# Moving the gate-weight loads, the modulation buffers and the expert-gate broadcasts in a transformer layer with a mixture of experts

## The edit

The `mod2` chunks get two buffers of their own in `XR`, where the first norm's modulation vectors lay, instead of ring slots. `wb` and the two gate-B weights are loaded, in program order, before the attention units of the half instead of after. The gate broadcasts of a stage leave `up_stage` and become `cb_stage`, called one stage ahead, between `up_stage` and `down_stage`; both experts use the two banks of one PSUM pair instead of the first bank of each pair.

```diff
+        wsx = [XR[:, i * 2048:(i + 1) * 2048].bitcast(BF16).rearrange("p (k n) -> p k n", n=512) for i in range(2)]
+
         def mod2_load(n):
-            _m2[n] = load_slot(wada_d[:, 2048 + n * 512:2048 + (n + 1) * 512].rearrange("(k p) n -> p k n", p=128))
+            i = n % 2
+            gdma(wsx[i], wada_d[:, 2048 + n * 512:2048 + (n + 1) * 512].rearrange("(k p) n -> p k n", p=128), [], [("wsx", i)], ("wsx", i))
 
         def mod2_chunk(n):
-            si_ = _m2[n]
+            i = n % 2
...
-                    lst.append((psm[:, col:col + 1], wsl[si_][:, k, j * 128:(j + 1) * 128], scb1[:, k:k + 1], k == 0, k == 7))
-            S.op("pe", mmgroup(lst), reads=[("ws", si_), "scb1"], writes=[("ps", 7)])
+                    lst.append((psm[:, col:col + 1], wsx[i][:, k, j * 128:(j + 1) * 128], scb1[:, k:k + 1], k == 0, k == 7))
+            S.op("pe", mmgroup(lst), reads=[("wsx", i), "scb1"], writes=[("ps", 7)])
...
             if half == 0:
+                S.alias([("wsx", 0), ("wsx", 1)], [("m1", c_, n_) for c_ in range(2) for n_ in range(4)] + [("A1", 0), ("A1", 1), "mod1b", "mod1c"])
                 mod2_load(0); mod2_load(1)
+            sb_ = load_slot(wb_d.rearrange("(k p) n -> p k n", p=128), wide=True)
+            sg_D = [load_slot(win_src(O_GB0)), load_slot(win_src(O_GB1))]
             NU = len(units)
...
-            sb_ = load_slot(wb_d.rearrange("(k p) n -> p k n", p=128), wide=True)
             wb_v = ER[:, sb_ * 4096:(sb_ + 1) * 4096].rearrange("p (k n) -> p k n", n=1024)
-            sg = [load_slot(win_src(O_GB0)), load_slot(win_src(O_GB1))]
+            sg = sg_D
...
             for el in range(2):
                 ex = 2 * g + el
-                ub = UPB[up_i[0]]; up_i[0] ^= 1
-                S.op("pe", mmgroup([(ps[ub[0]][:, tt * 128:(tt + 1) * 128], combb[:, c * 4 + tt, ex:ex + 1].to_broadcast([128, 128]), identb[:], True, True)
-                                    for tt in range(4)]), reads=["combb", "identb"], writes=[("ps", ub[0])])
-                S.op("act", lambda e, ub=ub, bi=bi, el=el: e.activation(out=cbs[bi][:, el, :], in_=ps[ub[0]][:], func=AF.Copy),
-                     reads=[("ps", ub[0])], writes=[("cbs", bi)] if el == 0 else [("cbs2", bi)])
-            for el in range(2):
-                ex = 2 * g + el
...
+        def cb_stage(sidx):
+            g, c = divmod(sidx, 4)
+            bi = sidx % 2
+            ub = UPB[up_i[0]]; up_i[0] ^= 1
+            for el in range(2):
+                ex = 2 * g + el
+                S.op("pe", mmgroup([(ps[ub[el]][:, tt * 128:(tt + 1) * 128], combb[:, c * 4 + tt, ex:ex + 1].to_broadcast([128, 128]), identb[:], True, True)
+                                    for tt in range(4)]), reads=["combb", "identb"], writes=[("ps", ub[el])])
+                S.op("act", lambda e, ub=ub, bi=bi, el=el: e.activation(out=cbs[bi][:, el, :], in_=ps[ub[el]][:], func=AF.Copy),
+                     reads=[("ps", ub[el])], writes=[("cbs", bi)] if el == 0 else [("cbs2", bi)])
...
+        cb_stage(0)
         up_stage(0)
+        cb_stage(1)
         for sidx in range(1, NS):
             up_stage(sidx)
+            if sidx + 1 < NS:
+                cb_stage(sidx + 1)
             down_stage(sidx - 1)
```

More of the change, by code:

```diff
@@ L679, in build_program @@
             if half == 0:
-                S.alias([("x1", t) for t in range(8)], [("m1", c, n) for c in range(2) for n in range(4)] + [("A1", 0), ("A1", 1), ("xs", 0), ("xs", 1), ("xs", 2), "xn", "scb", "mod1b", "mod1c"])
+                S.alias([("x1", t) for t in range(8)], [("m1", c, n) for c in range(2) for n in range(4)] + [("A1", 0), ("A1", 1), ("xs", 0), ("xs", 1), ("xs", 2), "xn", "scb", "mod1b", "mod1c", ("wsx", 0), ("wsx", 1)])
             else:
```

## What the kernel has to compute

```python
# per sample: x (2048, 1024), ctx (256, 1024), c (1024)
mod = silu(c) @ w_ada + b_ada                 # 6 x 1024: sh1, sc1, g1, sh2, sc2, g2
h = rmsnorm(x) * (1 + sc1) + sh1
b, cg, xin, q, k, v, ga, gb = split(h @ w_in)
ya = short_conv_branch(b, cg, xin) @ w_a      # 3-tap gated convolution
yb = window_attention(q, k, v, k_ctx, v_ctx, sink) @ w_b
x = x + g1 * ((sigmoid(ga) * ya + sigmoid(gb) * yb) @ w_o)
h = rmsnorm(x) * (1 + sc2) + sh2
combine = hierarchical_top2(h)                # (2048, 32) gates, two experts per token
y = 0
for e in range(32):                           # every expert is computed for every token
    a, u = split(h @ w_up[e])                 # 2 x 256
    y = y + combine[:, e:e+1] * ((silu(a) * u) @ w_down[e])
out = rmsnorm(x + g2 * y) * final_g
```

## The kernel as it stood

| what | value |
|---|---|
| time, median of 2 runs | 2355.22 us (2352.46 to 2357.98) |
| profiled execution: its own time, its span | 2354.17 us, 2352.6 us |
| TensorE matmul busy | 2007.0 us, 85% of the span |
| VectorE, ScalarE, GpSimd busy | 44%, 21%, 7% |
| chain that ended last, by engine | PE 81%, DMA 7%, issue 4%, ACT 4%, DVE 3% |
| granted TensorE clock, 1200 to 2100 us (expert loop) | 1.00 |
| granted TensorE clock, 300 to 500 us and 600 to 800 us (attention, gates) | 0.74; 0.73 and 0.74 |
| 1 MB weight load, issue to landing, median | `wada` 8.6 us, `win` 11.8 us, `wb` 11.9 us |

### Profiler output for the unedited kernel

One profiled execution on the slowest core, in us unless ns is written; L12 is line 12 of the kernel. 1 busy time (PEld: TensorE's weight loads), 2 busy tenths in 40 slices (PEclk: granted clock), 3 DMA queues, 4 the chain that ended last, 5 costly groups with the idle time before them and its releaser, 6 DMA issues.

```text
span 2352.6 us, 31055 instructions; the slowest of 8 cores (2332.2 to 2352.6 us)
## 1 busy us (share of the span) xinstructions
PE 2007.0 (85%) x10350; PEld 975.3 (41%) x10520; DVE 1038.9 (44%) x1719; ACT 497.9 (21%) x931; POOL 157.1 (7%) x173
## 2 busy tenths in 40 slices
PE   2359978889885868999999999999999999999975
PEld 1235335434342354444444444444444444444432
DVE  1442532345322474444444444444444444444445
ACT  0421117221171242111111111111111111111123
POOL 1000006000050010000000000000000000000000
PEclk9569985899957858999999999999999999999998
DMA  9533257353205260123123123123123123123002
GB/s 161 134 114 57 36 72 109 54 90 54 36 2 126 36 108 10 19 42 49 19 41 49 19 42 50 18 41 49 19 41 50 19 40 50 19 40 51 1 36 108
DMA packets 92231, 124.20 MB, mean 53 GB/s; under 512 B 5808, under 2 KB 74672, under 8 KB 91824
## 3 DMA queue, kind: packets, MB, share of 16 engines
q0 software_dynamic: 83152, 92.72, 25.9%
q1 hardware_dynamic: 8928, 29.49, 3.7%
HBM read 206.51 MB, written 8.39 MB: 91 GB/s over the span
## 4 chain that ended last, share of the span: by engine, by line
PE 81%; DMA 7%; issue 4%; ACT 4%; DVE 3%; POOL 0%; ACTq 0%; DVEq 0%; POOLq 0%; SPq 0%
PE ps L263 79%; DMA s_ER<-win 3%; PE ps L334 2%; DMA s_ER<-wada 2%; ACT s_MT L819 2%; DMA s_ER<-wo 1%; DMA s_XR<-x 1%; ACT s_OV L588 1%; DVE s_XR L325 0%; ACT s_HT L337 0%; DVE s_XR L877 0%; ACT s_OV L352 0%; DVE s_ER L507 0%; DVE s_OV L498 0%; DVE s_OV L501 0%
## 5 line engine op out<-in xcount | busy, mean ns | idle before, releaser
L263 PE MATMUL ps<-s_HT,s_ER 128*128 128x512 bf16 x5369 | 1212.6, 383 | 122.6 <-ACT s_MT L819 76.1
L263 PEld LDWEIGHTS ps<-s_HT,s_ER 128*128 128x128 bf16 x5520 | 539.8, 99 | 765.2 <-issue 143.4
L263 PE MATMUL ps<-s_ER,s_MT 128*128 128x512 bf16 x2293 | 515.3, 383 | 29.5 <-DMA s_ER<-wo 19.4
L832 DVE TENSOR_TENSOR s_MT<-ps,s_MT 128x512 bf16<-128x512 f32 x256 | 177.0, 691 | 658.8 <-PE ps L263 654.1
L855 DVE TENSOR_TENSOR s_XR<-ps,s_XR 128x512 f32<-128x512 f32 x512 | 346.8, 689 | 68.1 <-PE ps L263 36.6
L263 PEld LDWEIGHTS ps<-s_ER,s_MT 128*128 128x128 bf16 x2304 | 226.9, 99 | 307.6 <-issue 41.0
L831 ACT ACTIVATE s_MT<-ps 128x512 bf16<-128x512 f32 x256 | 152.9, 597 | 658.1 <-PE ps L263 635.6
L819 ACT ACTIVATE s_MT<-ps 128x512 bf16<-128x512 f32 x128 | 69.5, 594 | 496.0 <-PE ps L263 496.0
L263 PE MATMUL ps<-s_ER,s_XR 64*128 64x256 bf16 (+1 forms) x375 | 72.5, 398 | 64.1 <-DMA s_ER<-wada 42.9
L834 DVE TENSOR_TENSOR s_MT<-s_MT 128x512 bf16<-128x512 bf16 x256 | 109.0, 426 | 26.9 <-DVE s_MT L832 0.5
L334 PE MATMUL ps<-s_identf,s_XR 128*128 128x128 f32 x144 | 34.9, 424 | 65.1 <-DVE s_stat L363 58.9
(11 more groups left out here) (123 smaller groups left out, 856.2 us busy)
## 6 DMA issues: line engine op xcount, KB each, us to landing
s_ER<-wup POOLq DMA_DIRECT2D x32, 1024.0 KB, 10.4
s_ER<-win POOLq DMA_DIRECT2D x19, 1024.0 KB, 11.8
s_XR<-x SPq DMA_DIRECT2D x32, 512.0 KB, 8.3
s_ER<-wdn POOLq DMA_DIRECT2D x32, 512.0 KB, 11.9
s_ER<-wada POOLq DMA_DIRECT2D x12, 1024.0 KB, 8.6
out<-s_XR SPq DMA_DIRECT2D x16, 512.0 KB, 2.6
s_ER<-wo POOLq DMA_DIRECT2D x4, 1024.0 KB, 11.7
s_XR<-bada SPq DMA_DIRECT2D x2, 1024.0 KB, 17.9
```

The source lines that it names most:

```text
L263: ins = e.matmul(o, lhsT=l, rhs=r, start=s0, stop=s1)
L832: S.op("dve", lambda e, ub=ub, si_=si_: e.tensor_tensor(out=t2b[si_], in0=ps[ub[1]][:], in1=sab[si_], op=ALU.mult), reads=[("ps", ub[1]), ...
```

## On the chip

The kernel now needs 4.1% less time.

| | before | after |
|---|---|---|
| median time | 2354.09 us | 2261.53 us |
| ratio of the times, 95% interval | | 0.9589 [0.9578, 0.9601] |
| profiled execution, span of the slowest core | 2352.6 us (core 0) | 2254.5 us (core 3) |
| TensorE matmul busy, share of the span | 85% | 89% |
| chain that ended last, PE / DMA / ACT | 81% / 7% / 4% | 85% / 6% / 2% |

Some executions, here and in the experiments, were disturbed and are in the medians but not in the ratios, from which savings in run time are worked out: the change takes 97 us off 2354.

What follows compares the result with a forecast made beforehand. The prediction took TensorE to bound the kernel where the change acts, its waits being latency an earlier start can hide. 58 + 10 + 35 - 3 = 100 us off gave 2255 us, range 2236 to 2285.

Steps and rivals of the forecast that it cites:

- Stage gaps: Expert loop: TensorE's ordinary waits for the gate copies, about 62 times 0.94, or 58 us, should vanish.
- The reason given for it: Expert loop: broadcasts issued one stage ahead, before about 7 us of down-projection, into a PSUM pair the following matmuls don't take.
- The last two stages: End of expert loop: copies queue behind the final norm on ScalarE; 10 of the remaining 18 us counted as gained.
- Gate weights: Mixer: weight transfers moved ahead of attention cost nothing; 30 us of plain idle, up to 44 by the chain; 35 taken.
- The waits for the query weights: Mixer: the two Q loads, about 20 of TensorE's 36.7 us wait for projection weights, stay.
- Modulation chunks: Mixer: the chunks lose a buffer and share the queue with 3 MB of prefetch; perhaps 3 us given back.
- The rival, a lower clock in a denser loop: Expert loop: clock granted about 0.92 instead of 1.00 costs 110 us or more, 2365 us; called unlikely, slower 0.02.

## Review

### Why the prediction was right

**The main cause.** Two thirds of the gain, 65 of 97 us, come from the expert loop, where before TensorE stood still at the head of nearly every one of the 64 stages until ScalarE had copied a gate broadcast out of the PSUM bank that the next matmul was to write. From broadcast to next matmul a stage took 1.34 us before and 0.44 us after; 62 times 0.90 us is 56 us, and the last two stages give the rest. With only the loop's edits the time fell to 0.9713 [0.9696, 0.9729] of that before, 68 us. The other third, some 30 us, is weight transfers moved from behind attention to ahead of it: with only the mixer's edits the time fell to 0.9873 [0.9849, 0.9897]. The forecast added 58 + 10 + 35 - 3 = 100 us up from the same places, so its mechanism held; where the terms are off, and where one was right by luck, follows.

**Stage gaps, forecast 58 us: about 56.** The size held by luck: two errors cancelled. The 0.94 us per stage came from the total wait of one core (76.1 us), whose trace lacks the record of the first matmul of nearly every stage; six other cores show 63.2 or 63.3 us, and 0.72 us of idle time in a stage. But idle time starts only where the last broadcast ends, and after the change the next matmul already starts 0.17 us before that end; from start to start the gap lost is 0.90 us, and the median stage became 0.88 us shorter (22.05 to 21.17 us).

**The reason given for it: more than was needed.** The forecast named two things, the issue ahead of 7 us of down-projection and a bank pair that the next matmuls don't take. Each is enough alone. With only the banks changed, at the old place, the kernel took 2294.59 us, a ratio of 0.9729; with only the place changed, in the old banks, 2294.97 us, a ratio of 0.9729 too; the kernel before took 2358.85 us in the same series. The wait was a write to a bank still being read. The copies themselves (1.08 us) were never urgent: the first product that uses them comes 3.5 us or more after they end.

**The last two stages, forecast 10 of 18 us: 9 to 10.** ScalarE runs the final norm of four token tiles there, so the copies, and after the change the Silu, stand in its queue. The two waits fell from 8.9 to 9.3 us each to 3.9 us, as TensorE meets the queue two pairs of matmuls (7 us) later. They fell by 5 us and not by 7, since what TensorE then waits for ends later than the copies did: ScalarE first loads a table, 1.28 us, and the Silu takes 0.60 us. With the banks alone changed they were 5.5 us, since one pair, not two, can run ahead.

**Gate weights, forecast 35 us: 32.** The forecast lay between 30 us of plain idle time and 44 us by the chain; the plain idle time was right. Attention with gate B became 7.5 us shorter in the first half and 24.8 us in the second, and on the slowest core before, TensorE had waited 2.5 + 4.4 us and 11.2 + 14.1 us for these weights. The waits for the query weights, forecast at about 20 us, stayed: 19.7 us on the slowest core after. The first half gives less because the last modulation chunk and its expansion ran on TensorE while the old transfers were under way; in the second half nothing did.

**Modulation chunks, forecast 3 us given back: none there, about 2 us elsewhere.** No chunk waits for its weights during attention with two buffers. Instead the stretch from the first output projection to the second attention became 2.0 us longer on average, by core from 3 us shorter to 8 us longer. TensorE's wait for the output projection's weights there makes up 1.7 us of that (9.6 to 11.3 us, means of the eight cores); for the residual rows of `x`, which are now loaded after the last modulation chunk, TensorE does not wait at all. Part of it may be spread: three kernels with the mixer as before took 186.3 to 187.5 us for that stretch, against 186.0 and 188.0 us. Why that wait grew stays open.

**The rival, a lower clock in a denser loop, did not come.** The granted clock was 1.00 from 1200 to 2000 us in both kernels. The Trainium skill (TensorE: Matmul & The Clock Gate, A second HAM failure mode: psum-queue depth-cycling) describes a kernel whose short idles between groups of matmuls, with PSUM banks cycled in each iteration, made the clock swing between its two levels. No run here shows that: with a gap of 0.72 us every 22 us the clock stayed at 1.00, so closing the gaps returned the gaps and no clock.

### What to carry to other kernels

When an engine waits for another to empty a PSUM bank, look first at which bank the next write takes: letting it take a free bank was worth as much here (64 us) as issuing the work a stage ahead (64 us), and is the smaller edit. The Trainium skill (Perfetto Trace Analysis, Optimization Strategy) says that a gap that repeats on the engine that should be saturated can mean too little SBUF or PSUM for the next tile; here, by the runs, the same four banks, taken in another order, were enough. A load that stands behind an engine's other work in the program is issued that late: moved ahead of attention, weights that had cost 25 us in the second half cost no wait.

### What was not expected of the hardware

The idle time that a row gives depends on the records that the trace kept: the same wait read 76.1 us on a core that lacks the first matmul record of 62 stages and 63.3 us on others, while the loop took the same time on both (1455.3 to 1456.7 us on all eight). Starts of instructions of the same kind are the safer measure.

A long wait near the end costs more than itself. Weight loads of the kernel before, after the longest idle time of the loop (start us, us, engine, line; idle before):

```profile
2268.26 0.14 PEld L263 LDWEIGHTS ps<-s_HT,s_ER 128*128 128x128 bf16 x2 [9.06 <-issue]
...
2268.67 0.15 PEld L263 LDWEIGHTS ps<-s_HT,s_ER 128*128 128x128 bf16 x1 [0.27 <-issue]
2269.10 0.15 PEld L263 LDWEIGHTS ps<-s_HT,s_ER 128*128 128x128 bf16 x1 [0.28 <-issue]
2269.52 0.15 PEld L263 LDWEIGHTS ps<-s_HT,s_ER 128*128 128x128 bf16 x1 [0.28 <-issue]
```

Granted clock of the same kernel in that stretch, the third number from the end:

```profile
2268.00:2274.00 6.00, 5.33 (x13) 2.02 (x15) 1.21 (x1) 2.41 (x4) 0.00 (x0) 0.52 0.45 178
```

TensorE had waited 9.29 us for ScalarE's copy; the clock is then 0.52, about the 1.2 GHz level, and the matmuls come every 0.43 us until 2273.8, where in the loop a stage's 64 take 13.8 us, 0.216 us each. Some twelve of them ran at that pace: 12 x 0.21 = 2.6 us on top of the wait. The change shortened the wait but did not win this back: after its wait of 3.87 us the kernel after shows the same pace, weight loads every 0.43 us from 2180.90 to 2186.02 on core 3.
